# Attention probabilities turned by a transposing DMA instead of TensorE, two steps per slot

## The diff under test

The transposes by TensorE and the division by GpSimd go away. ScalarE writes the high half of the probabilities as float16, scaled by the reciprocal sum on the way; VectorE writes the low half as probability x reciprocal - high, in one pass from SBUF. Both halves lie untransposed in a ring of three. The sync engine's queue then transposes them from SBUF to SBUF, one transfer for each half of each step (128 x 768 float16 for a full band), into a ring of six. VectorE scales the sums by one small operation before the reciprocal. The PSUM banks of the transposes become a second pair of score banks, and all engines go by slots of two steps: two steps of scores, a whole projection, then the outputs of the two steps of two slots earlier.

```diff
-        pts = [m.sb("probsT_hi", [P, 2, 2, BAND], F16), m.sb("probsT_lo", [P, 2, 2, BAND], F16)]
+        rows = [m.sb("probs_hi", [P, 3, 2 * BAND], F16), m.sb("probs_lo", [P, 3, 2 * BAND], F16)]
+        pts = [m.sb("probsT_hi", [P, 6, 2 * BAND // P, P], F16), m.sb("probsT_lo", [P, 6, 2 * BAND // P, P], F16)]
...
-        p_s, p_t = m.ps("p_scores", [P, 2, 512]), m.ps("p_probsT", [P, 2, 512])
+        p_s, p_r = m.ps("p_scores", [P, 2, 512]), m.ps("p_scores_odd", [P, 2, 512])
...
+        def turned(U):
+            return 32 * (U // 3 + 1)
+        def packed(part, U, h):
+            nk = band(U % NBLK)[1]
+            return rows[part][:, U % 3, h * nk * P:(h + 1) * nk * P]
+        def packed_pair(part, U):
+            return rows[part][:, U % 3, 0:2 * band(U % NBLK)[1] * P]
...
+                def turn(U, part):
+                    nk = band(U % NBLK)[1]
+                    if part:
+                        sp.wait_ge(s_pl, 2 * U + 2)
+                    else:
+                        sp.wait_ge(s_ph, 2 * U + 2)
+                    if U >= 6:
+                        sp.wait_ge(s_pv, U - 5)
+                    sp.dma_start_transpose(pts[part][:, U % 6, 0:2 * nk, :], packed_pair(part, U)).then_inc(s_tr[U % 3], 16)
+                load(1, 0)
+                load(1, 1)
+                for W in range(NW):
+                    if W >= 6 and W % 8 == 6 and W // 8 + 2 < QT:
+                        load(W // 8 + 2, 0)
+                    if W >= 9 and W % 8 == 1 and W // 8 + 1 < QT:
+                        load(W // 8 + 1, 1)
+                    for part in range(2):
+                        for U in (2 * W, 2 * W + 1):
+                            turn(U, part)
...
-                def divided(U):
-                    wd = band(U % NBLK)[1] * P
-                    s = sb[:, U % 3, :, 0:wd]
-                    pool.wait_ge(s_ri, U + 1)
-                    nc.gpsimd.tensor_tensor(s, s, spread(ri[:, U % 3, :], wd), ALU.mult).then_inc(s_pn, 1)
...
-                def evac_probs(U):
-                    nk = band(U % NBLK)[1]
-                    act.wait_ge(s_pt, U + 1)
-                    if U >= 2:
-                        act.wait_ge(s_pv, U - 1)
+                def high(U):
+                    r, wd = U % 3, band(U % NBLK)[1] * P
+                    act.wait_ge(s_ri, U + 1)
+                    if U >= 3:
+                        act.wait_ge(s_tr[r], turned(U - 3))
                     for h in range(2):
-                        nc.scalar.activation(pts[0][:, U % 2, h, 0:nk * P], p_t[:, h, 0:nk * P], ACT.Copy, scale=WS).then_inc(s_pe, 1)
+                        nc.scalar.activation(packed(0, U, h), sb[:, r, h, 0:wd], ACT.Copy, scale=ri[:, r, h:h + 1]).then_inc(s_ph, 1)
...
+                for W in range(NW + 4):
+                    p, n, g, u = step(2 * W)
+                    if u == 0 and 1 <= g <= NU // 4:
+                        gate(g - 1)
+                    if u == 2 and g + 1 < NU // 4:
+                        q_evac(g + 1)
+                    if W < NW:
+                        if n == 10 and p < QT - 1:
                             act.wait_ge(s_q, g + 2)
                             split(p + 2, 0, w[0])
                         if n == 0 and p:
                             act.wait_ge(s_g, g)
                             split(p + 1, 1, w[0])
-                        if u == 1 and g + 1 < NU // 4:
-                            q_evac(g + 1)
-                        if u == 3:
-                            gate(g)
-                        if U in (NU - 12, NU - 10):
-                            h = (U - (NU - 12)) // 2
+                        exps(2 * W)
+                        exps(2 * W + 1)
+                        high(2 * W)
+                        high(2 * W + 1)
...
-                    if U:
-                        pe.wait_ge(s_ad, U)
+                    if U >= 2:
+                        pe.wait_ge(s_ad, U - 1)
                     else:
-                        pe.wait_ge(s_zero, 1)
+                        pe.wait_ge(s_zero, U + 1)
...
-                def probsT(U):
-                    pe.wait_ge(s_pn, U + 1)
-                    if U:
-                        pe.wait_ge(s_pl, 2 * U)
-                    for h in range(2):
-                        for j in range(band(U % NBLK)[1]):
-                            mm = nc.tensor.transpose(p_t[:, h, j * P:(j + 1) * P], sb[:, U % 3, h, j * P:(j + 1) * P], ident[:, :])
-                    mm.then_inc(s_pt, 1)
...
-                    pe.wait_ge(s_pl, 2 * U + 2)
+                    pe.wait_ge(s_tr[U % 3], turned(U))
...
-                for U in range(NU + 3):
-                    if U < NU:
-                        p, n, g, u = step(U)
-                        scores(U)
-                        T, ks = n // 4, range(4 * (u % 2), 4 * (u % 2) + 4)
+                for W in range(NW + 2):
+                    if W < NW:
+                        p, n, g, u = step(2 * W)
+                        scores(2 * W)
+                        scores(2 * W + 1)
                         if g + 1 == NU // 4:
-                            job, ks = (p, g, T, 1), range(2 * u, 2 * u + 2)
+                            project(p, g, n // 4, 1, range(2 * u, 2 * u + 4))
+                        elif u == 0:
+                            project((g + 1) // 4, g + 1, (g + 1) % 4, 0, range(KT))
                         else:
-                            job = ((g + 1) // 4, g + 1, (g + 1) % 4, 0) if u < 2 else (p, g, T, 1)
-                    if U >= 3:
-                        outputs(U - 3)
-                    if 2 <= U < NU + 2:
-                        probsT(U - 2)
-                    if U < NU:
-                        project(*job, ks)
-                    elif U < NU + 2:
-                        next_u(U - NU, range(KT))
+                            project(p, g, n // 4, 1, range(KT))
+                    else:
+                        next_u(W - NW, range(KT))
+                    if W >= 2:
+                        outputs(2 * W - 4)
+                        outputs(2 * W - 3)
...
-                def probs_lo(U):
-                    nk = band(U % NBLK)[1]
-                    if U >= 2:
-                        dve.wait_ge(s_pv, U - 1)
-                    for h in range(2):
-                        dve.wait_ge(s_pe, 2 * U + h + 1)
-                        nc.vector.scalar_tensor_tensor(out=pts[1][:, U % 2, h, 0:nk * P], in0=p_t[:, h, 0:nk * P], scalar=WS,
-                                                       in1=pts[0][:, U % 2, h, 0:nk * P], op0=ALU.mult, op1=ALU.subtract).then_inc(s_pl, 1)
...
+                    nc.vector.tensor_scalar(sm[:, r, :], sm[:, r, :], 1.0 / WS, None, ALU.mult).then_inc(s_rs, 1)
+                    dve.wait_ge(s_rs, U + 1)
                     nc.vector.reciprocal(ri[:, r, :], sm[:, r, :]).then_inc(s_ri, 1)
+                def low(U):
+                    r, wd = U % 3, band(U % NBLK)[1] * P
+                    dve.wait_ge(s_ri, U + 1)
+                    if U >= 3:
+                        dve.wait_ge(s_tr[r], turned(U - 3))
+                    for h in range(2):
+                        dve.wait_ge(s_ph, 2 * U + h + 1)
+                        nc.vector.scalar_tensor_tensor(out=packed(1, U, h), in0=sb[:, r, h, 0:wd], scalar=ri[:, r, h:h + 1], in1=packed(0, U, h),
+                                                       op0=ALU.mult, op1=ALU.subtract).then_inc(s_pl, 1)
...
+                for W in range(NW + 4):
+                    p, n, g, u = step(2 * W)
+                    if W == NW:
+                        low(2 * W - 1)
+                    if u == 0 and g >= 2:
+                        gated(g - 2)
+                    if W < NW:
+                        biased(2 * W)
+                        maxima(2 * W)
+                        biased(2 * W + 1)
+                        if W:
+                            low(2 * W - 1)
+                        maxima(2 * W + 1)
+                        reciprocals(2 * W)
+                    if u == 2 and g + 1 < NU // 4:
+                        q_lo(g + 1)
+                    if u == 0 and 1 <= g <= NU // 4:
                         gate(g - 1)
+                    if W < NW:
                         if n == 10 and p < QT - 1:
                             split(p + 2, 0, *w)
                         if n == 0 and p:
                             split(p + 1, 1, *w)
+                        low(2 * W)
+                        reciprocals(2 * W + 1)
```

More of the change, by code:

```diff
@@ L2382, in attn_mix @@
         sb = m.sb("probs", [P, 3, 2, BAND + 1])
-        pts = [m.sb("probsT_hi", [P, 2, 2, BAND], F16), m.sb("probsT_lo", [P, 2, 2, BAND], F16)]
+        rows = [m.sb("probs_hi", [P, 3, 2 * BAND], F16), m.sb("probs_lo", [P, 3, 2 * BAND], F16)]
+        pts = [m.sb("probsT_hi", [P, 6, 2 * BAND // P, P], F16), m.sb("probsT_lo", [P, 6, 2 * BAND // P, P], F16)]
         og = m.sb("gated", [P, GROUP])
         nm, sm, ri = (m.sb(x, [P, 3, 2]) for x in ("neg_max", "sum", "rsum"))
```

(126 more changed lines are left out.)

## The program it belongs to

```python
s = jnp.einsum('bnqkgd,bnskd->bnkgqs', qb, kw).astype(jnp.float32) * scale
...
s = jnp.where(valid[None, :, None, None], s + bias[None, None], NEG)
...
m = jnp.maximum(jnp.max(s, axis=-1, keepdims=True), sk)
p = jnp.exp(s - m)
p = p / (jnp.sum(p, axis=-1, keepdims=True) + jnp.exp(sk - m))
o = jnp.einsum('bnkgqs,bnskd->bnqkgd', p.astype(v.dtype), vw)
```

## The kernel as it stood

| | |
|---|---|
| time, median of 3 runs | 2345.09 us (2344.5 to 2346.41) |
| the profiled execution's own time | 2344.97 us |
| its span | 2343.0 us |
| busy over the span: TensorE, VectorE, ScalarE, GpSimd | 97%, 62%, 48%, 37% |
| first and last start of a score product (64 steps) | 1692.3 and 1973.4 us |
| 1695 to 1990 us: TensorE, VectorE, ScalarE, GpSimd busy | 293.28, 216.45, 181.99, 107.08 us of 295 |
| the same stretch: granted clock, DMA share | 1.00, 0.03 |

### Its profile

One profiled execution on the slowest core, in us unless ns is written; L12 is line 12 of the kernel. 1 busy time (PEld: TensorE's weight loads), 2 busy tenths in 40 slices (PEclk: granted clock), 3 DMA queues, 4 the chain that ended last, 5 costly groups with the idle time before them and its releaser, 6 DMA issues. The chain is left out here.

```text
span 2343.0 us, 35223 instructions
## 1 busy us (share of the span) xinstructions
PE 2264.8 (97%) x13534; PEld 1165.1 (50%) x13534; DVE 1458.6 (62%) x2401; ACT 1124.1 (48%) x2179; POOL 876.7 (37%) x673
## 2 busy tenths in 40 slices
PE   8999999998998999999999998999999999999998
PEld 4555555543444445454454554444655555444443
DVE  6999999977555245545445446678377776245323
ACT  7766666686763334334344334333266665333211
POOL 2988888878895111111102010444033333000000
PEclk9999999999999999999999999999999999999999
DMA  5011110033334400100000012223200000102232
GB/s 210 28 45 46 46 46 24 28 119 124 125 119 157 90 2 6 55 1 23 37 1 6 1 55 81 82 90 108 73 10 14 16 1 1 41 19 97 74 108 90
DMA packets 54301, 134.71 MB, mean 57 GB/s; under 512 B 5423, under 2 KB 25519, under 8 KB 53112
## 3 DMA queue, kind: packets, MB, share of 16 engines
q1 hardware_dynamic: 54136, 132.46, 17.1%
HBM read 96.65 MB, written 35.80 MB: 57 GB/s over the span
## 5 line engine op out<-in xcount | busy, mean ns | idle before, releaser
L1178 DVE SCALAR_TENSOR_TENSOR cv_tap_sum<-cv_glu,cv_prm,cv_tap_sum 128x1024 f32<-128x1024 f32 x326 | 418.9, 1288 | 11.9 <-ACT cv_tap_sum L666 2.4
L931 POOL TENSOR_TENSOR mixed<-mixed,cv_tap_products 128x1024 f32<-128x1024 f32 x153 | 363.9, 2379 | 78.0 <-ACT cv_tap_products L681 62.5
L100 PE MATMUL cv_proj<-H_hi,cv_w_ga 128*128 128x416 f16 (+1 forms) x640 | 217.2, 339 | 8.2 <-DVE H_lo L1151 8.2
L101 PE MATMUL cv_proj<-H_lo,cv_w_ga 128*128 128x416 f16 (+1 forms) x640 | 217.3, 339 | 0.0
L102 PE MATMUL cv_proj<-H_hi,cv_w_ga 128*128 128x416 f16 (+1 forms) x640 | 217.2, 339 | 0.0
L100 PE MATMUL gm_vr<-gm_wvr_hi,H_hi 128*128 128x512 f16 x512 | 195.1, 381 | 0.0
L101 PE MATMUL gm_vr<-gm_wvr_lo,H_hi 128*128 128x512 f16 x512 | 195.1, 381 | 0.0
L102 PE MATMUL gm_vr<-gm_wvr_hi,H_lo 128*128 128x512 f16 x512 | 195.1, 381 | 0.0
L1860 POOL TENSOR_TENSOR gm_q_inter<-gm_q_rel,gm_block_decays 128x512 f32<-128x512 f32 x16 | 16.7, 1047 | 453.5 <-ACT gm_block_decays L1942 417.6
L681 ACT ACTIVATE cv_tap_products<-cv_glu,cv_prm 128x1024 f32<-128x1024 f32 x138 | 151.6, 1138 | 35.5 <-POOL mixed L931 35.4
L2470 POOL TENSOR_TENSOR at_probs<-at_probs,at_rsum 128x768 f32<-128x768 f32 (+1 forms) x64 | 90.3, 1411 | 165.3 <-DVE at_rsum L2754 165.3
(11 more groups left out here) (461 smaller groups left out, 5718.2 us busy)
## 6 DMA issues: line engine op xcount, KB each, us to landing
cv_w_stage<-conv_w SPq DMA_DIRECT2D x24, 512.0 KB, 3.9
mixed<-gla_w SPq DMA_DIRECT2D x8, 1024.0 KB, 7.8
go_rows<-h_rows SPq DMA_DIRECT2D x16, 512.0 KB, 4.0
h_rows<-go_rows SPq DMA_DIRECT2D x16, 512.0 KB, 2.8
pl_sums_a<-h_rows SPq DMA_DIRECT2D x16, 512.0 KB, 3.5
out<-pl_sums_a SPq DMA_DIRECT2D x16, 512.0 KB, 2.6
cv_tap_products<-gate_z SPq DMA_DIRECT2D x24, 256.0 KB, 4.7
mixed<-xT SPq DMA_DIRECT2D x12, 416.0 KB, 8.6
```

The lines of the kernel that those rows point to most:

```text
L100: nc.tensor.matmul(out, w_hi, x_hi, start=first, stop=False)
L101: nc.tensor.matmul(out, w_hi, x_lo, start=False, stop=False)
L931: nc.gpsimd.tensor_tensor(c_unit(U), c_unit(U), prod[:, r % 3, :], ALU.add).then_inc(s_add, 1)
L1178: nc.vector.scalar_tensor_tensor(out=acc_unit(U), in0=window(U, k), scalar=col(U // 2, k), in1=acc_unit(U), op0=ALU.mult, op1=ALU.add).the ...
```

## Forecast, written ahead of the run

TensorE set the pace before; VectorE was to set it after, with slots of about 8.3 us, 0.9 less. Over 32 slots that is 29 us, 25 us after narrower bands: 2320 us, between 2304 and 2365.

## Timing with the edit

New time over old: 1.0082, so slower.

The changed kernel takes 2362.5 us, the kernel before beside it 2344.8 us: a ratio of 1.0082, with an interval of 1.0061 to 1.0104. It is slower by about 18 us. The profiled execution took 2367.49 us, over a span of 2365.8 us.

The account below looks back on a forecast made before the run.

Parts of the forecast that it names:

- gain of 25 us: Attention stage: 0.9 us less per slot over 32 slots, 29 us, reduced to 25 us for narrower bands.
- the transposes by TensorE would cost nothing any more: TensorE, interior step: the transposes' 0.71 us of 4.61 us goes; scores, projections and outputs stay.
- TensorE would need 7.8 us a slot: TensorE, slot of two steps: 2 x (4.61 - 0.71) = 7.8 us instead of 9.2.
- VectorE would then set the pace: Attention stage: without TensorE's transposes, VectorE sets the slot, at about 8.3 us.
- the new order makes VectorE wait once in a slot: VectorE, after the second minimum: waits for ScalarE's exponentials and first high half, about 1.8 us, some 0.9 filled.
- The sum: VectorE's slot: 5.8 us of passes, an estimated 1.5 us of other work, and one wait partly filled.
- The slot of 8.3 us: Two-step slot in the attention stage, set by VectorE: about 8.3 us, 0.9 less than before.
- the low halves: VectorE, each slot: four low halves at 0.53 us each, within its 5.8 us.
- 4 us were taken off for narrow bands: Attention stage: 8 of the 64 steps have a narrower band, so 29 us of gain becomes 25 us.
- transposing transfers might be served one after another at 2.5 us each: Sync queue, four per slot: a slot of 10 us, 26 us slower, near 2371 us; slower side's chance 0.27.
- the slower side: Whole kernel slower than before: chance 0.27, strongest way being transposing transfers served serially, near 2371 us.

## Looking back

### Why the prediction was wrong

The prediction forecast a gain of 25 us, to 2320 us; the changed kernel took 2362.5 us beside 2344.8 us before.

The main cause: the new order puts VectorE's gated pass at the head of every second slot, right behind the end of a chain on two other engines, and there is only one gated buffer. The pass must wait until the buffer's last contents are stored. ScalarE's store stands behind the two last high halves of the slot, which need the reciprocal that VectorE made just before; GpSimd's store follows that. The chain took 3.05 us in full, and over 14 groups VectorE stood still for 38.4 us. With a second gated buffer and nothing else changed the kernel took 2327.67 us, 34.8 us less, and 0.9943 of the kernel before, where it had been 1.0082. With the one buffer kept and the pass moved behind the gate pass of the slot, where it starts 5.8 us after the slot's first bias pass (1855.44 and 1849.68) in a gap that VectorE has there anyway, it took 2321.92 us, 0.9919 of it.

Point by point:

- That the transposes by TensorE would cost nothing any more, and that TensorE would need 7.8 us a slot: right, the trace has about 7.5 us of scores, projection and outputs. TensorE gave up the path as forecast.
- That VectorE would then set the pace: right. TensorE waits for VectorE's gate, q and weight halves, and VectorE for TensorE hardly at all (12 us in the stage).
- That the new order makes VectorE wait once in a slot: this is the step that failed. The wait that was named, for ScalarE's high halves, is there (1.1 us in a full slot where it shows, 30.0 us in all; forecast were 0.9 us a slot, 29 us). The sum left out a second one. The diff moved the gated pass from the end of a step, where the next use of its buffer was 18.4 us away and the stores had long run (the pass at 1851.41, the low store ending near 1856.2, the next pass at 1869.85), to the head of a slot, and the high store to the end of the slot before it. The store came 3.0 us after its pass before (1851.41 and 1854.38) and 16.7 us after it now (1841.70 and 1858.44). A buffer that had been free for 13.6 us when the next pass came is now freed only as that pass waits for it. The sum put this wait at nothing; it measured 38.4 us.
- The slot of 8.3 us: without the second wait it is close. A slot without the gated pass ran from its first bias pass at 1869.09 to the end of its last reciprocal at 1877.24, 8.15 us, and with two gated buffers a pair took 16.83 us, 8.4 a slot. A term that was too small is the low halves, 0.60 us in place of 0.53, four a slot.
- The gain of 25 us: too high even without the wait. With two buffers it was 12.7 us. The forecast slot was set against a full-band slot before of 9.2 us, and 4 us were taken off for narrow bands; over the whole stage the slots before had 2 x (1973.4 - 1692.3) / 63 = 8.9 us, and those with two buffers (1954.9 - 1688.9) / 31 = 8.6 us, a difference of 0.3 us, or 11 us over 32 slots. The full-band slots that were read fell from 9.2 to 8.4 us, nearly as forecast; why the average over the stage gained less was not taken apart.
- That transposing transfers might be served one after another at 2.5 us each: they do not set the pace here. Each lands in 2.7 or 2.8 us, the outputs that read them come two slots later, and TensorE waited for them 2.5 us in all. With those of the low halves left out (the outputs take the high halves in their place) the time was 2364.66 us as against 2362.5, and 2326.1 against 2327.67 with two gated buffers. The outcome came out on the slower side by another way than the one that was named for it.

The Trainium skill, on the page "Advanced Engine Details and Errata", section "X-Bar Transpose (TRN2)", says that such transfers are as fast as ordinary ones. The trace neither confirms nor refutes it: 192 KB (128 x 768 float16) land in 2.7 us from SBUF to SBUF, a plain store of 208 KB to DRAM in 1.9 us, a plain load of 256 KB from DRAM in 4.7 us, and no ordinary transfer of this size from SBUF to SBUF is there to compare.

### What to carry to other kernels

When a diff changes the order of work, take every operation that moved and list who last reads or stores the buffer that it overwrites, and where that reader now stands in its own engine's order; a buffer count that was ample in the old order can be the tightest resource of the new one. When the pace passes to an engine that used to have slack, its waits start to cost time (38.4 us of them gone gave back 34.8 us here), so they must all be summed, also those that were free before. Moving an operation into a gap which the engine has anyway can be worth at least as much as a second buffer: here 2321.92 against 2327.67 us, with intervals that overlap, and 8 us less of VectorE's wait for the high halves (21.9 against 29.9).

### What was not expected of the hardware

With float32 probabilities read from SBUF and a scale per partition, ScalarE's high half took 591 ns on average (471 with PSUM as the source and a constant scale), and VectorE's low half 597 (534). Source and kind of scale changed together, and no run separates them. Other operations of the changed kernel's trace, all with a constant scale, allow an estimate. On ScalarE a 128 x 512 store to float16 took 616 ns from SBUF and 577 from PSUM, so the source would account for some 39 of the 121 ns that a 128 x 384 half became longer (484 to 605). On VectorE a low half of 128 x 1024 weights from SBUF took 1216 ns; less 640 elements at the 1.05 ns by which the passes grow per element ((614 - 480) / 128), that is some 545 ns for 128 x 384, beside 551 from PSUM, so the source would cost it nothing and the scale per partition all of the 63 ns (551 to 614).

The transposing transfers are many small packets: 54,301 packets in the whole execution before, 152,605 after, and the busy share of the DMA engines rose: in four stretches of 75 us from 1692 to 1992 it was 0.01 to 0.05 before and 0.36 to 0.49 after. With the half of them left out, which brought the share down to 0.18 to 0.30, the time did not change.

TensorE's granted clock was 1.00 over the stage before; in the changed kernel it was 0.98, 0.98, 0.93 and 0.86 in four stretches of 75 us from 1692 to 1992. After a wait of 2.90 us, products that otherwise follow each other every 0.21 us (the 2.4 GHz level) came every 0.43 us (1.2 GHz) for three microseconds:

```profile
1848.30 0.61 PE L100 MATMUL front<-H_hi,at_w_hi 128*128 128x512 f16 x1 [2.90 <-DVE at_w_lo L2687]
...
1849.55 0.63 PE L100 MATMUL front<-H_hi,at_w_hi 128*128 128x512 f16 x1
1849.98 0.63 PE L101 MATMUL front<-H_lo,at_w_hi 128*128 128x512 f16 x1
...
1851.83 0.38 PE L100 MATMUL front<-H_hi,at_w_hi 128*128 128x512 f16 x1
1852.05 0.38 PE L101 MATMUL front<-H_lo,at_w_hi 128*128 128x512 f16 x1
```

What that cost by itself was not measured. VectorE, which set the pace, waited for TensorE only 12.0 us in the whole stage (6.4 + 5.6), and still 11.2 us (6.4 + 4.8) with two gated buffers, where the clock was 1.00 from 1692 to 1917.
